# Two chunks routed before the projection in front of them is finished

### What does this kernel compute?

```python
mix = branches @ w_out
x = norm_or_sum(x, gate * mix)          # block 1: layer norm twice; block 2: one rms norm
h = normalized(x) * (1 + scale) + shift
group  = argmax(h @ w_group + b_group)          # 4 groups
experts = top2 of (h @ w_expert + b_expert) in that group    # 8 experts each
y[token] += share * (silu(h @ w1[e]) * (h @ w3[e])) @ w2[e]  # the two chosen experts
```

### What does the change do?

- The projection of a chunk is issued by halves, the last one in two pieces. The logits of chunk 0 come before the second half of chunk 2, those of chunk 1 before chunk 3. The counts of chunks 0 and 1 (`tensor_early`) come in the middle of the last half.
- VectorE chooses for chunks 0 and 1 after chunk 2's norms and places them (`first_places`) between the two halves of chunk 3.
- The pair 0 products of chunks 0 and 1 (`early_rows`) move in between the logits of chunks 2 and 3 (block 1) or right behind them (block 2). 25 of the idle products become 10 in block 1 and 4 in block 2.
- `place_rows` moves from inside the first expert product to the middle of `first_rows`; in block 2 the rows of pair 1 are turned within pair 0's product, not behind it.
- The turned chunks lie in two alternating buffers, so turning chunk c waits for the logits of chunk c - 2; the first sigmoid waits for `shares_ready`.

```diff
@@ MixOut.tensor
-        projected(0)
-        projected(1)
+        low, high = range(KC // 2), range(KC // 2, KC)
+        projected(0, 0)
+        projected(0, 1)
+        projected(1, 0)
+        projected(1, 1)
         turned(0, 0)
         turned(0, 1)
-        projected(2)
+        projected(2, 0)
+        logits(0, 0)
+        logits(0, 1)
         turned(1, 0)
         turned(1, 1)
-        projected(3)
-        turned(2, 0)
-        turned(2, 1)
-        logits(0)
+        projected(2, 1)
+        logits(1, 0)
+        logits(1, 1)
+        projected(3, 0)
+        if self.affine is None:
+            turned(2, 0)
+            turned(2, 1)
+        projected(3, 1, low)
+        route.tensor_early(pe)
+        projected(3, 1, high)
         if self.affine is not None:
-            logits(1)
+            turned(2, 0)
+            turned(2, 1)
+            experts.early_rows(pe, 0, range(KC))
+            logits(2, 0)
+            logits(2, 1)
             turned(3, 0)
             turned(3, 1)
+            experts.early_rows(pe, 1, low)
+            logits(3, 0)
+            logits(3, 1)
+            experts.early_rows(pe, 1, high)
+            self.keep_warm(pe, 6)
         else:
             turned(3, 0)
+            logits(2, 0)
+            logits(2, 1)
             turned(3, 1)
-            logits(1)
-        logits(2)
-        logits(3)
+            logits(3, 0)
+            logits(3, 1)
+            experts.early_rows(pe, 0, range(KC))
+            experts.early_rows(pe, 1, range(KC))
@@ MixOut.scalar, kept(c)
+                if c >= 2 and h == 0:
+                    act.wait_ge(S["logits_done"], c - 1)
-                act.activation(k.hT[:, 4 * h:4 * h + 4, c * P:(c + 1) * P], ...
+                act.activation(self.xT[c % 2][:, 4 * h:4 * h + 4, :], ...
@@ MixOut.vector
                 first.half(dve, c, h)
+                if c == TC - 1 and h == 0:
+                    route.first_places(dve, 0, 2)
...
             dve.drain().then_inc(S["rstd_ready"], 1)
+            if c == 2:
+                route.groups(dve, 0, 2)
+                route.experts(dve, 0, 2)
@@ Route.vector
-        self.groups(dve, 0, 2)
-        self.experts(dve, 0, 2)
         self.groups(dve, 2, 4)
-        self.first_places(dve, 0, 2)
         self.experts(dve, 2, 4)
...
-        self.first_places(dve, 2, 4)
-        for s in range(2):
-            dve.tensor_tensor(self.el2[:, s * TC:(s + 1) * TC, :], oh[s], counts, ALU.mult)
-        dve.drain()
-        dve.tensor_reduce(self.earlier[:], self.el2, AX.X, ALU.add)
         for kind, name in ((0, "token"), (1, "target")):
             dve.tensor_tensor(self.values[:, :, kind, :], ...)
+        self.first_places(dve, 2, 4)
+        before(0, 2)      # the same product and sum as above, two chunks at a time
+        before(2, 4)
         dve.drain()
         self.slots(dve, 0)
@@ Experts.tensor, first_rows
                 if kc == KC // 2 - 1:
                     last.then_inc(S["first_turned"], 1)
+                    self.route.place_rows(pe, 0)
@@ Experts.tensor, up
-                if isinstance(j, int) and m == 0 and u == 0 and kc == 1:
-                    self.route.place_rows(pe, 0)
@@ Experts.tensor, of_pass
-                within = (lambda: turn_rows(j, 1)) if early and not isinstance(j, int) else None
+                within = (lambda: turn_rows(j, 1)) if early else None
...
                 if isinstance(j, int) and m == 0:
-                    if early:
-                        turn_rows(j, 1)
                     self.route.place_shares(pe, 0)
@@ Experts.scalar, of_pass
+                if isinstance(j, int) and m == 0:
+                    act.wait_ge(self.route.S["shares_ready"], 1)
                 act.activation(self.sig[:], self.up_ps[0][:, 0:F], ACT.Sigmoid)...
@@ half_end, TensorE
-                out.tensor(pe)
-                out.keep_warm(pe, 12)
-                route.tensor_early(pe)
-                out.keep_warm(pe, 5)
-                experts.early_rows(pe)
+                out.tensor(pe, route, experts)
                 route.tensor_late(pe)
-                out.keep_warm(pe, 8)
+                out.keep_warm(pe, 4)
                 experts.tensor(pe, added)
```

More of the change, by code:

```diff
@@ L1751, in __init__ @@
         self.gain = memory.at(f"{tag}_gain", at, [P, D])
+        self.xT = [memory.at(f"{tag}_xT{b}", k.hT_at + 4 * b * KB, [P, KC, P]) for b in range(2)]
         self.norms = []
@@ L1768, in sync, with tensor @@
                 sp.dma_start(row[:], self.k.i["norm_rows"][self.affine + name:self.affine + name + 1, :].broadcast_to([P, D])).then_inc(self.rows_loaded, 16)
-    def tensor(self, pe):
+    def tensor(self, pe, route, experts):
         k, S = self.k, self.S
@@ L1774, in tensor, with projected @@
         last.then_inc(S["gain_turned"], 1)
-        def projected(c):
-            for h in range(2):
-                n = 2 * c + h
+        def projected(c, h, slices=range(KC)):
+            n = 2 * c + h
+            if slices[0] == 0:
                 if c == 0:
@@ L1782, in projected @@
                     pe.wait_ge(S["part_free"], n - 3)
[L1783 to L1787, removed]
+            for kc in slices:
+                if c == 0 and kc in self.early:
+                    continue
+                last = pe.matmul(self.ps[n % 4][:, :], self.source[:, kc, c * P:(c + 1) * P], self.weights.w[h][:, kc, :],
+                                 start=(kc == 0), stop=(kc == KC - 1), skip_group_check=True)
+            if slices[-1] == KC - 1:
                 last.then_inc(S["done"], 1)
@@ L1796, in turned, with logits @@
             last.then_inc(S["turned"], 1)
-        def logits(c):
+        def logits(c, h):
             n = N_GRP + N_EXP
[L1800 to L1805, removed]
-                                 start=(kc == 0), stop=(kc == KC - 1))
-            last.then_inc(S["logits_done"], 1)
@@ L1809, in tensor @@
-        projected(0)
-        projected(1)
+            pe.wait_ge(S["kept"], 2 * c + h + 1)
+            if c == 2 and h == 0:
+                pe.wait_ge(S["part_free"], 2 * TC - 1)
+            for kc in range(4 * h, 4 * h + 4):
+                last = pe.matmul(self.logits_ps[c // 2][:, c % 2 * n:(c % 2 + 1) * n], self.xT[c % 2][:, kc, :], self.w_router[:, kc, :],
+                                 start=(kc == 0), stop=(kc == KC - 1))
+            if h == 1:
+                last.then_inc(S["logits_done"], 1)
@@ L1844, in kept @@
                 act.wait_ge(S["turned"], 2 * c + h + 1)
-                act.activation(k.hT[:, 4 * h:4 * h + 4, c * P:(c + 1) * P], self.turn_ps[h][:, :].rearrange("p (k s) -> p k s", k=4),
+                if c >= 2 and h == 0:
+                    act.wait_ge(S["logits_done"], c - 1)
+                act.activation(self.xT[c % 2][:, 4 * h:4 * h + 4, :], self.turn_ps[h][:, :].rearrange("p (k s) -> p k s", k=4),
                                ACT.Copy).then_inc(S["kept"], 1)
@@ L1867, in scalar, with vector @@
                 kept(c)
-    def vector(self, dve):
+    def vector(self, dve, route):
         k, S, gain = self.k, self.S, self.gain
@@ L1919, in __init__ @@
         at = memory.base + 4 * KB
+        self.over = at + 4 * (2 * TC * 2 * 3 * PAIRS + 2 * TC * SLOTS)
         sizes = dict(values=2 * TC * 2 * 3 * PAIRS, placed=2 * TC * SLOTS,
@@ L1924, in __init__ @@
             if n == "lg":
-                self.over = at
+                at = k.hT_at + 8 * KB
             tiles[n] = memory.at(f"{tag}_{n}", at, [P, size])
@@ L2055, in vector, with before @@
         k, S, small, lg = self.k, self.S, self.small, self.lg
-        oh = [self.ohs[:, s * TC:(s + 1) * TC, :] for s in range(2)]
         counts = self.count_ps[:, 0:TC * N_EXP].rearrange("p (c n) -> p c n", n=N_EXP)
-        self.groups(dve, 0, 2)
-        self.experts(dve, 0, 2)
+        counted = self.el2.rearrange("p (s c) n -> p s c n", s=2)
+        both = self.ohs.rearrange("p (s c) n -> p s c n", s=2)
+        earlier = self.earlier[:].rearrange("p (s c) -> p s c", s=2)
+        def before(a, b):
+            dve.tensor_tensor(counted[:, :, a:b, :], both[:, :, a:b, :], counts[:, a:b, :].unsqueeze(1).broadcast_to([P, 2, b - a, N_EXP]), ALU.mult)
+            dve.drain()
+            dve.tensor_reduce(earlier[:, :, a:b], counted[:, :, a:b, :], AX.X, ALU.add)
         self.groups(dve, 2, 4)
-        self.first_places(dve, 0, 2)
         self.experts(dve, 2, 4)
@@ L2329, in first_product, with early_rows @@
                          skip_group_check=True)
[L2331 to L2337, removed]
+    def early_rows(self, pe, c, slices):
+        if c == 0:
+            pe.wait_ge(self.mix.S["part_free"], 2 * TC - 2)
+            pe.wait_ge(self.route.S["first_placed"], 1)
+        pe.wait_ge(self.mix.S["scaled"], c + 1)
+        for kc in slices:
+            self.first_product(pe, kc, c)
     def turn_gain(self, pe):
@@ L2946, in _ @@
             def _(dve):
-                out.vector(dve)
+                out.vector(dve, route)
```

### What did one profiled run look like?

The page is one execution under the profiler, slowest core; times in us unless marked ns, Lnnn a source line. Parts: engine busy times, 40 slices in busy tenths (PEclk is TensorE's granted clock), DMA queues, the critical chain, the costliest instruction groups (busy, mean ns, idle before and its releaser), DMA issues. The chain is left out here.

```text
span 1872.8 us, 22069 instructions
## 1 busy us (share of the span) xinstructions
PE 1689.1 (90%) x8104; PEld 959.3 (51%) x8104; DVE 743.0 (40%) x1926; ACT 437.6 (23%) x1063; POOL 117.4 (6%) x141
## 2 busy tenths in 40 slices
PE   6999999999999999999987777778899999898776
PEld 3656565576667888656322222222368555533222
DVE  6566764525556655462111110101555543221114
ACT  4323232214542000022101010101222431222211
POOL 1100000000100000000100000000100000011100
PEclk9999999999999999999999999999999999899999
DMA  9855462801111622476999999999621244599995
GB/s 363 304 200 234 161 257 82 298 28 44 48 71 41 258 84 90 201 322 243 420 428 427 427 426 428 425 428 424 245 68 52 91 176 201 204 420 427 425 425 242
DMA packets 67447, 474.61 MB, mean 253 GB/s; under 512 B 11333, under 2 KB 12677, under 8 KB 45968
## 3 DMA queue, kind: packets, MB, share of 16 engines
q1 hardware_dynamic: 51456, 398.76, 52.6%
q0 software_dynamic: 14736, 70.32, 9.6%
q10 hardware_dynamic: 1152, 4.19, 0.5%
HBM read 458.58 MB, written 34.64 MB: 263 GB/s over the span
## 5 line engine op out<-in xcount | busy, mean ns | idle before, releaser
L2394 PE MATMUL moe_ps<-moe_up,moe_hg 128*64 128x512 f32 x1536 | 357.1, 612 | 95.8 <-DMA moe_up<-in_exp_up 35.7
L2394 PEld LDWEIGHTS moe_ps<-moe_up,moe_hg 128*64 128x64 f32 x1536 | 111.0, 140 | 335.7 <-issue 231.7
L2428 PE MATMUL moe_ps<-moe_down,moe_midT 128*64 128x512 f32 x720 | 163.8, 598 | 22.2 <-DMA moe_down<-in_exp_down 20.0
L570 PE MATMUL mx_pair<-hT,hg_w 128*128 128x512 f32 x336 | 149.1, 596 | 0.4 <-DMA hg_w<-in_w_hg 0.4
L2509 ACT ACTIVATE moe_sig<-moe_ps 128x512 f32<-128x512 f32 (+1 forms) x32 | 15.7, 491 | 523.5 <-PE moe_ps L2394 523.4
L2538 DVE COPY moe_midT<-moe_ps 128x512 f32<-128x512 f32 (+1 forms) x32 | 17.9, 558 | 256.6 <-PE moe_ps L2409 256.6
L2548 DVE SCALAR_TENSOR_TENSOR moe_res<-moe_ps,moe_route_slot_share,moe_gain 128x512 f32<-128x512 f32 x64 | 45.1, 746 | 178.8 <-PE moe_ps L2428 178.8
L2428 PEld LDWEIGHTS moe_ps<-moe_down,moe_midT 128*64 128x64 f32 x720 | 49.4, 136 | 115.8 <-issue 87.1
L570 PEld LDWEIGHTS mx_pair<-hT,hg_w 128*128 128x128 f32 x336 | 62.1, 190 | 72.9 <-issue 72.1
L219 DVE CUSTOM_DVE_ANT_0 rest_w<-rest_w,onT 128x1024 f32<-128x1024 f32 x80 | 92.6, 1221 | 8.6 <-DMA rest_w<-in_mod_late 8.6
L2530 DVE TENSOR_TENSOR moe_mid<-moe_sig,moe_ps 128x512 f32<-128x512 f32 (+1 forms) x32 | 17.7, 555 | 140.1 <-PE moe_ps L2394 137.5
(11 more groups left out here) (487 smaller groups left out, 2600.0 us busy)
## 6 DMA issues: line engine op xcount, KB each, us to landing
moe_down<-in_exp_down SPq DMA_DIRECT2D x44, 2048.0 KB, 37.3
moe_up<-in_exp_up SPq DMA_DIRECT2D x31, 2048.0 KB, 37.7
moe_up<-in_exp_gate SPq DMA_DIRECT2D x31, 2048.0 KB, 38.2
moe_up<-in_exp_in SPq DMA_DIRECT2D x31, 2048.0 KB, 33.3
rest_w<-in_mod_second POOLq DMA_DIRECT2D x7, 2560.0 KB, 15.6
hg_w<-in_w_hg SPq DMA_DIRECT2D x32, 512.0 KB, 7.0
rest_w<-in_mod_rest POOLq DMA_DIRECT2D x8, 2048.0 KB, 9.1
xn<-in_w_merge SPq DMA_DIRECT2D x32, 512.0 KB, 4.4
```

The costliest lines, as they stand in the source:

```text
L570: last = pe.matmul(proj[bank][:, :], w[s][:, kc, :], k.hT[:, kc, :], start=(kc == 0), stop=(kc == KC - 1))
L2394: last = pe.matmul(self.up_ps[u][e * SLOTS:(e + 1) * SLOTS, :], self.hg[m % 2][:, kc, e * SLOTS:(e + 1) * SLOTS], w[:, e, kc % 4, :], star ...
L2428: last = pe.matmul(self.res_ps[side][e * SLOTS:(e + 1) * SLOTS, :], self.midT[:, f, e * SLOTS:(e + 1) * SLOTS], w[:, e, side * 512:(side + ...
```

### How long did it take before?

| what | us |
|---|---|
| median of the runs | 1876.38 |
| the profiled execution, its span | 1874.49, 1872.8 |
| TensorE busy, VectorE busy | 1689.1, 743.0 |
| block 1: last half of the projection taken up by VectorE (L1883) | 832.00 |
| block 1: VectorE through with chunk 3's norms, choosing of chunks 0 and 1 begins (L2006) | 840.27 |
| block 1: choosing of chunks 2 and 3 begins (L2006) | 845.60 |
| block 1: first count product (L1955), first pair 0 product (L2327) | 850.31, 852.32 |
| block 1: first product of the experts (L2394) | 862.02 |
| block 2: last half of the projection taken up by VectorE (L1883) | 1581.96 |
| block 2: choosing of chunks 2 and 3 begins (L2006) | 1590.73 |
| block 2: first product of the experts (L2394), first one of pair 1 | 1606.62, 1626.07 |
| last link of the chain that ended last | 1867.09 to 1867.83 |

### What was predicted before the run?

Bound taken: the expert weights' stream, waiting for TensorE's first freed slot and, in block 2, pair 1's gathered rows. Gains of 7 and 8 us sum to 15, less 2 for waits: 1863 us, 8 in 10 between 1855 and 1872.

### Faster or slower?

The edit saved 1.3% of the run time.

The changed kernel takes 1851.67 us (median of four runs, 1847.45 to 1852.92) against 1874.77 us for the kernel before (four runs): a ratio of 0.9871, 95% interval 0.9848 to 0.9894, so 1.3% faster, 23.1 us by the medians. The profiled executions have spans of 1872.8 and 1850.8 us, 22.0 us apart.

A forecast was written before the change was run, and what follows sets the result against it.

The forecast's parts named there:

- the stream is the bound: Each block, from its first expert product on: bound by the expert weights' stream, with DMA engines full at 427 GB/s.
- the time between the filled ring and the first freed slots: Block 1, ahead of the experts: DMA engines nearly still for 16 us, at shares of 0.20 and 0.01.
- the projection ends 4.5 us later in block 1 and 5.4 in block 2: Projection's last half: ends about 4.5 and 5.4 us later, as two chunks' logits (1.71 us each) and counts precede its end.
- the choice for chunks 2 and 3 comes 4.9 us and the first freed slot 7 us earlier in block 1: Block 1, behind the projection: choice ready near 849 instead of 853.86, first freed slot about 857 instead of 864.00.
- the choosing for chunks 2 and 3 begins as before: Block 2, behind the projection: choosing for chunks 2 and 3 begins at about 1591, unchanged.
- the row numbers come 9 us earlier: Block 2, before the gather of pair 1's rows: row numbers ready some 9 us earlier.
- the gather again takes 7.75 us: Block 2: pair 1's gather, if again 7.75 us from 1610.60, lands at about 1609.5 instead of 1618.35.
- pair 1's product begins 8 us earlier: Block 2, after the gather lands: pair 1's expert product begins 8 us earlier.
- The 2 us taken off: Deduction from the summed gain: 2 us for TensorE's waits at the counts and a gather in a fuller stream.
- 15 less 2: Whole kernel: summed gain of 15 us, from 7 in block 1 and 8 in block 2, with 2 taken off for waits.

### Why was the prediction wrong?

The main cause of the outcome: the weights' stream, which bounds the experts of both blocks, stands still for a shorter time ahead of them, and in block 2, where more than half of the gain lies, this comes from the small last part of the change, not from choosing for two chunks ahead of the projection's end. With only that last part (the product that delivers the row numbers, `place_rows`, put before the first expert product, pair 1's rows turned in the middle of pair 0's product) the kernel took 1862.13 us, 12.8 us less than the kernel before (median of 1874.96 in the runs beside it); with everything but that part 1864.68 us, 10.3 us less.

- That the stream is the bound, and that the time between the filled ring and the first freed slots is what the change shortens: right. The stream moved 427 GB/s in the middle of block 1's experts before and after, and its share between 856 and 864 us went from 0.01 to 0.91.
- That the projection ends 4.5 us later in block 1 and 5.4 in block 2: right. It ended 4.6 and 5.3 us later, counted from the start of each block's projection (1575.78 against 1581.96 us where the whole block starts 11.47 us earlier).
- That the choice for chunks 2 and 3 comes 4.9 us and the first freed slot 7 us earlier in block 1: right within a microsecond, 4.8 and 6.1. But the choice owes little to the earlier choosing: with 21 of the 25 idle products (put in only to keep TensorE's clock up) gone and the old order kept, it already came 4.0 us earlier. What the order adds comes behind the choice: in the old order TensorE was then still at pair 0's first products, 6.33 us of them at a clock of 0.50 to 0.83, which the changed kernel has done by then at full speed. The gain of block 1 was larger than this slot, 8.8 us by the way to block 2 (738.7 and 729.9). From the slot to the end of pair 0's second product it took 17.3 us before and 15.0 after, since `place_rows` no longer stands inside the first product and the 1.2 us of waiting for pair 1's rows are gone. The order is worth 5 to 6 us there: without the early choosing, but with everything else, the slot came at 78.0 instead of 72.5 us and the block took 6.0 us more (two profiles of one program differed by up to 3.7 us in this block).
- That in block 2 the choosing for chunks 2 and 3 begins as before, that the row numbers come 9 us earlier because of the early choosing, and that the gather again takes 7.75 us: all three wrong, and the errors nearly cancelled. The choosing began 4.0 us later from the block's start (70.6 against 66.6): TensorE stood 1.21 us for the last chunk, its clock fell to 0.50, and the last logits took 3.63 us instead of 1.71. The choice was ready at 74.1 us against 74.4, so the order won nothing there; pair 0's first products behind it took 5.14 us instead of 3.57. The gather was still issued 5.1 us earlier (81.4 against 86.5), and just as early, at 81.1, with the old order of choosing: what brings it forward is mainly the place of `place_rows`, and up to 1.7 us may be scatter, since the kernel before issued its gather at 84.8 in a profile of the same program up to that point. The gather in turn landed in 4.3 us. It was now issued 2.8 us ahead of the first weight piece; issued 2.0 us behind it, it took 7.5 to 7.9 us in the three kernels that placed the row numbers late and waited for it.
- That pair 1's product begins 8 us earlier, and this is block 2's gain: this is the step that failed, as a term of the sum. The product began 9.3 us earlier, and it also ran 2.7 us shorter, 7.09 us instead of 9.81, which the sum left out. Before, TensorE had stood 3.75 us for the gathered rows and 1.98 us before the product, which waited until ScalarE was through with these late rows and then, with VectorE, had taken pair 0's product; its granted clock was 0.50 from the turning of these rows into the first half of their product; after, it was 1.00. The Trainium skill, page "TensorE: Matmul & The Clock Gate", section "What's actually happening", says that in the kernels measured there the clock gate passed either 4 or 8 of every 8 pulses and nothing between. The traces agree so far as they go: the windows here show 0.50 or 1.00, or a value between them where a window holds a change of the clock. 9.3 and 2.7 make the 12.1 us, within rounding, by which TensorE's first wait for a slice of the experts' second weights, where the stream takes over as the bound, came earlier in block 2 (163.4 us from the block's start against 151.3).
- The 2 us taken off for waits that the new order brings, and for a gather in a fuller stream: not borne out. Such a wait came, the 1.21 us with the low clock behind it, but the waits that the last part of the change removed in the same block outweighed it, and the gather ran ahead of the weight pieces, not among them.

So block 1 gave 8.8 us and block 2 12.1 up to its weights' bound, 20.9 in place of 15 less 2. Of the profiled difference of 22.0 us, another 2.6 are scatter ahead of the change, and 1.5 were given back between that first wait in block 2 and the end (185.3 us before, 186.8 after). So the two profiles place 19.4 us in the two blocks. The medians are 23.1 us apart, with a 95% interval of 19.9 to 28.5; the 3.7 us between are not placed by any profile, and are as much as block 1 differed between two profiles of one program. Of the 10.1 us that the forecast of 13 lacked, 1.8 are block 1, 2.6 block 2, 2 the deduction, and these 3.7.

What stays open: whether the slower clock before pair 1's product is worth its 2.7 us by itself. A trial with idle products in the wait ran 8.68 us of them, over twice as long as the wait, and ended 0.16% slower. Also open is why the gather landed sooner: the runs show that it did so when issued ahead of the weight pieces, but nothing else was varied to show that the pieces slow it.

### What carries over to other kernels?

When a change has a large part and a small one beside it, price both on their own from the chain of waits: here the small one, a gather issued before the weights' pieces instead of behind them and its rows turned while a product still runs, was worth more than the reordering. Where a bounding stream waits for an engine to free its buffers, count every step up to the second and third freed buffer, with the duration that each step will have at the clock it will meet, not only the step that frees the first. Idle products that keep TensorE's clock up are not free when they stand ahead of a step that another engine waits for: VectorE had waited 4.11 and 3.58 us behind them in the two blocks, and without 21 of the 25 the kernel took 1867.41 us, 0.46% less.

### What did the runs show of the hardware that was not expected?

- The same gather of pair 1's rows landed in 4.2 to 4.4 us when it was issued 2.8 us before the first weight piece and in 7.5 to 7.9 us when issued 2.0 us behind it (block 2, four kernels each, by the list of DMA issues).
- The same 32 instructions of a pair's product took 7.09 us at a granted clock of 1.00 and 8.78 to 9.81 us where TensorE had just stood for rows or for ScalarE.
- One idle product is two instructions, and 38 of them took 8.68 us at full clock; taking 21 of 25 out saved 2.2 us of the chain in block 1, with the clock at 0.50 to 0.55 for longer.
- The moment at which the granted clock fell scattered between executions: in three kernels with the same program in that stretch, 24 idle instructions of block 2 took 2.76, 2.76 and 4.38 us, at a mean granted clock of 1.00, 1.00 and 0.62.
